# The input projection of a two-layer trunk on eight cores: token rows as quarter jobs ahead of the near-token blocks

### Which function is being tuned?

```python
m_l = jnp.split((s_lat @ w_mod[i] + b_mod[i])[:, None, :], 6, axis=-1)
hl = modulate(rmsnorm(xl, g_mix_pre[i]), m_l[0], m_l[1])      # h * (1 + scale) + shift
hc = modulate(rmsnorm(xc, g_mix_pre[i]), m_c[0], m_c[1])
qa, ka, va, qb, kb, vb, rb, z_fwd, z_bwd = jnp.split(h @ w_in, cuts, axis=-1)
z = z_low @ w2 + b;  log_a = jax.nn.log_sigmoid(z) / GLA_TAU
b = jnp.cumsum(blk(log_a), axis=2)                            # in chunks of 64 tokens
kc * jnp.exp(b_last - b);  qt = blk(q) * jnp.exp(b);  kt = kc * jnp.exp(-b)
```

### What was edited?

The job list is reordered: the first na_query block and the two query blocks come before the low jobs, then 24 quarter jobs for the token rows (each set by half of the tokens and half of the contraction, `part`), then the other three na_query and four gate blocks. A set's PSUM halves stay open over its two parts. Weight chunks pass through two places instead of four double ones for the rows. The far decays stand at the first four row jobs, the near ones at every second job from the sixth. Modulation product 2 is issued before the slice loop, product 3 after its first slice. Near stores count on semaphores of their own, and SP stores the gate blocks at the end.

```diff
-A_JOBS = [("z", 0), ("key", 0), ("key", 1)] + [("low", n) for n in range(LOW)] + [("query", c) for c in range(KW // P)] \
-    + [("na_query", c) for c in range(NAW // P)] + [("gate", c) for c in range(VW // P)]
-KV_JOBS = [("rows", (s, h)) for s in range(SETS) for h in range(2)]
-P_JOBS = A_JOBS + KV_JOBS
+P_JOBS = [("z", 0), ("key", 0), ("key", 1), ("query", 0), ("query", 1), ("na_query", 0)] + [("low", n) for n in range(LOW)] \
+    + [("rows", (s, part, half)) for s in range(SETS) for part in range(2) for half in range(2)] \
+    + [("na_query", c) for c in range(1, NAW // P)] + [("gate", c) for c in range(VW // P)]
+KV_STORED = FIRST_ROWS + 4 * (2 * NAW // SET_COLS) - 1
...
-    far_at = {7: [0, 1], 8: [2, 3]}
-    near_at = {9 + n: n for n in range(LOW)}
+    far_at = {FIRST_ROWS + n: n for n in range(LOW)}
+    near_at = {FIRST_ROWS + LOW + 1 + 2 * n: n for n in range(LOW)}
...
+    place_of = [(0, 1, 2, 0, 1)[c] if c < 5 else (c + 1) % 2 for c in range(C)]
+    for c in range(3, C):
+        split_at.setdefault(max(last_job[before_in_place[c]] + 1, 2), []).append(c)
...
 @block.sync
+                for j in stored_jobs:
+                    if kind[j] == "gate":
+                        store(sp, j)
+                sp.wait_ge(gate_stored, 16 * (VW // P))
...
 @block.scalar
                 mod_copy(0)
                 mod_copy(1)
                 split(0)
+                mod_copy(2)
+                high(0)
                 split(1)
-                high(0)
+                high(1)
+                mod_copy(3)
+                for d in range(2, KD):
+                    high(d)
                 split(2)
-                high(1)
-                mod_copy(2)
-                high(2)
-                mod_copy(3)
-                for d in range(3, KD):
-                    high(d)
...
 @block.tensor
+                pe.wait_ge(root_s, 1)
+                mod_products(0)
                 pe.wait_ge(rstd, 1)
...
                 mod_turns(1)
+                mod_products(2)
+                mod_turns(2)
                 pe.wait_ge(root_s, 2)
                 for K in range(KD):
...
+                    if K == 0:
+                        mod_products(3)
                     if K == 1:
-                        mod_products(2)
-                    if K == 2:
-                        mod_turns(2)
-                        mod_products(3)
-                    if K == 3:
                         mod_turns(3)
...
                     elif kind[j] == "rows":
-                            for K in range(KD):
-                                w = slice(K * SET_COLS, (K + 1) * SET_COLS)
+                            for k in range(KD // 2):
+                                K = part * KD // 2 + k
+                                w = slice(k * SET_COLS, (k + 1) * SET_COLS)
...
-                                                  start=(K == 0 and n == 0), stop=(K == KD - 1 and n == 2))
+                                                  start=(K == 0 and n == 0 and i % 2 == 0), stop=(K == KD - 1 and n == 2), skip_group_check=True)
...
 @block.vector
+                mod_sums(2)
                 normalise(2)
                 low_part(1)
-                low(2)
                 normalise(3)
                 low_part(2)
-                mod_sums(2)
-                low_part(3)
                 mod_sums(3)
                 derive(1)
+                low_part(3)
...
                 low_part(KD - 1)
+                low(2)
...
 @block.gpsimd
-                for j in stored_jobs:
...
+                    if j in store_no and kind[j] != "gate":
+                        store(pool, j)
+                    if j == KV_STORED:
                         gather_rows()
```

More of the change, by code:

```diff
@@ L1344 @@
 LOW = 2 * KW // P
-A_JOBS = [("z", 0), ("key", 0), ("key", 1)] + [("low", n) for n in range(LOW)] + [("query", c) for c in range(KW // P)] \
-    + [("na_query", c) for c in range(NAW // P)] + [("gate", c) for c in range(VW // P)]
 SETS, SET_COLS = 6, 256
 HALF_TILES = TOK // P // 2
-KV_JOBS = [("rows", (s, h)) for s in range(SETS) for h in range(2)]
-P_JOBS = A_JOBS + KV_JOBS
-CHUNKED = [j for j, (kind, _) in enumerate(A_JOBS) if kind != "low"]
+P_JOBS = [("z", 0), ("key", 0), ("key", 1), ("query", 0), ("query", 1), ("na_query", 0)] + [("low", n) for n in range(LOW)] \
+    + [("rows", (s, part, half)) for s in range(SETS) for part in range(2) for half in range(2)] \
+    + [("na_query", c) for c in range(1, NAW // P)] + [("gate", c) for c in range(VW // P)]
+FIRST_ROWS = next(j for j, (kind, _) in enumerate(P_JOBS) if kind == "rows")
+KV_STORED = FIRST_ROWS + 4 * (2 * NAW // SET_COLS) - 1
+IN_BLOCK = {"z": 0, "key": 1, "query": 1 + KW // P, "na_query": 1 + 2 * KW // P, "gate": 1 + 2 * KW // P + NAW // P}
+IN_BLOCKS = IN_BLOCK["gate"] + VW // P
+CHUNKS = [(j, IN_BLOCKS + 2 * what[0] + what[1] if kind == "rows" else IN_BLOCK[kind] + what)
+          for j, (kind, what) in enumerate(P_JOBS) if kind != "low" and (kind != "rows" or what[2] == 0)]
 def proj_stage(nc, net):
@@ L1358, in proj_stage @@
     kind = [k for k, _ in P_JOBS]
-    first_rows = len(A_JOBS)
     NEAR_SEGS = [(0, WIN_OFF, NEAR, 0), (512, WIN, CTXN, NEAR)]
     ALL_SEGS = [(s * 512, a, b - a, a) for s, (a, b, _) in enumerate(S_A)]
[L1363 to L1375, removed]
+    C = len(CHUNKS)
+    chunk_of = {j: c for c, (j, _) in enumerate(CHUNKS)}
+    chunk_of.update({j: chunk_of[j - 1] for j in range(J) if kind[j] == "rows" and P_JOBS[j][1][2]})
+    last_job = [max(j for j in chunk_of if chunk_of[j] == c) for c in range(C)]
+    place_of = [(0, 1, 2, 0, 1)[c] if c < 5 else (c + 1) % 2 for c in range(C)]
+    before_in_place = {c: max(x for x in range(c) if place_of[x] == place_of[c]) for c in range(3, C)}
+    split_at = {}
+    for c in range(3, C):
+        split_at.setdefault(max(last_job[before_in_place[c]] + 1, 2), []).append(c)
+    closes = [kind[j] in ("na_query", "gate") or (kind[j] == "rows" and P_JOBS[j][1][1] == 1) for j in range(J)]
+    stored_jobs = [j for j in range(J) if closes[j]]
     store_no = {j: m for m, j in enumerate(stored_jobs)}
+    POOL_STORES = sum(kind[j] != "gate" for j in stored_jobs)
     by_act = [kind[j] in ("z", "key", "low", "query") or (j in store_no and store_no[j] % 2 == 0) for j in range(J)]
     by_dve = [kind[j] == "low" or (j in store_no and store_no[j] % 2 == 1) for j in range(J)]
-    far_at = {7: [0, 1], 8: [2, 3]}
-    near_at = {9 + n: n for n in range(LOW)}
+    far_at = {FIRST_ROWS + n: n for n in range(LOW)}
+    near_at = {FIRST_ROWS + LOW + 1 + 2 * n: n for n in range(LOW)}
     with ExitStack() as ctx:
@@ L1403, in proj_stage @@
         in_cut = [[memr[:, at + o * 1024:at + (o + 1) * 1024] for o in range(2)] for at in cut_at]
-        set_cut = [[memr[:, LATE + (2 * r + o) * 2048:LATE + (2 * r + o + 1) * 2048] for o in range(2)] for r in range(2)]
         out = [out_mem[:, r * TOK:(r + 1) * TOK] for r in range(4)]
@@ L1438, in proj_stage @@
              "diff", "e3", "e2", "qt", "kd", "kt", "decs", "dec_outs"))
-        g_stored = net.g_stored
+        g_stored, near_stored = net.g_stored, net.near_stored
         stored, base = net.stored, [16 * n for n in net.stores]
-        net.stores = [n + len(range(r, len(stored_jobs), 4)) for r, n in enumerate(net.stores)]
+        net.stores = [n + len(range(r, POOL_STORES, 4)) for r, n in enumerate(net.stores)]
+        gate_stored = sem("gate_stored")
         def evacuated(eng, j):
@@ L1453, in cut_of @@
         def cut_of(c):
[L1454 to L1459, removed]
+            return in_cut[place_of[c]]
         def place_free(eng, c):
@@ L1464, in place_free, with store @@
                 eng.wait_ge(product, 2)
[L1465 to L1472, removed]
-        g_rows = lambda what, n: net.g_d[(what * LOW + n) * P:(what * LOW + n + 1) * P, :]
+            elif c >= 3:
+                eng.wait_ge(mm, last_job[before_in_place[c]] + 1)
+        g_rows = lambda what, n: net.g_d[(what * LOW + n) * P:(what * LOW + n + 1) * P, :]
+        def store(eng, j):
+            m = store_no[j]
+            src = out[m % 4]
+            if kind[j] == "rows":
+                s, _, half = P_JOBS[j][1]
+                d_, s_ = (net.kv_d, s) if s < 4 else (net.gv_d, s - 4)
+                dst = d_.rearrange("(t p) c -> p t c", p=P)[:, half * HALF_TILES:(half + 1) * HALF_TILES, s_ * SET_COLS:(s_ + 1) * SET_COLS]
+                src = src.rearrange("p (t c) -> p t c", c=SET_COLS)
+            else:
+                c = P_JOBS[j][1]
+                dst = (net.qa_d if kind[j] == "na_query" else net.r_d)[c * P:(c + 1) * P, :]
+                src = src[:, 0:T0]
+            evacuated(eng, j)
+            eng.dma_start(dst, src).then_inc(gate_stored if kind[j] == "gate" else stored[m % 4], 16)
         with nc.Block() as block:
@@ L1485, in load_chunk @@
                         sp.wait_ge(wlo, c - 2)
-                    sp.dma_start(raw[c % 3], net.w_p[c]).then_inc(w_in[c % 3], 16)
```

(77 more changed lines are left out.)

### What does the profiler show before the change?

One profiled execution on the slowest core, in us unless ns is written; L12 is line 12 of the kernel. 1 busy time (PEld: TensorE's weight loads), 2 busy tenths in 40 slices (PEclk: granted clock), 3 DMA queues, 4 the chain that ended last, 5 costly groups with the idle time before them and its releaser, 6 DMA issues. The chain is left out here.

```text
span 1689.5 us, 25724 instructions; the slowest of 8 cores (1670.6 to 1689.5 us)
## 1 busy us (share of the span) xinstructions
PE 1394.4 (83%) x10452; PEld 1274.0 (75%) x10452; DVE 733.8 (43%) x1446; ACT 553.2 (33%) x1039; POOL 276.6 (16%) x324
## 2 busy tenths in 40 slices
PE   3588699999487866967879999999998894777978
PEld 2466599998355654646769999999998894667977
DVE  3436731110234433463676444446436551643421
ACT  2235321110234431324444333334444441433310
POOL 0001420012100000211232111111334121311100
PEclk9787799999689987987889999999999898988989
DMA  9311362215857659737322222224554345615984
GB/s 304 106 38 35 121 207 84 76 57 164 246 162 215 176 148 310 217 133 245 117 70 93 79 82 84 84 84 126 178 159 142 124 153 149 194 36 188 313 280 148
DMA packets 110421, 250.35 MB, mean 148 GB/s; under 512 B 10976, under 2 KB 59520, under 8 KB 110176
## 3 DMA queue, kind: packets, MB, share of 16 engines
q1 hardware_dynamic: 78320, 184.31, 34.8%
q10 hardware_dynamic: 23920, 35.65, 7.3%
q0 software_dynamic: 8064, 28.75, 5.1%
HBM read 220.44 MB, written 28.24 MB: 147 GB/s over the span
## 5 line engine op out<-in xcount | busy, mean ns | idle before, releaser
L2864 PE MATMUL body_ps<-body_region,body_w_hi 128*128 128x388 f32 (+1 forms) x2496 | 530.1, 318 | 33.9 <-DVE body_region L2983 12.9
L2864 PEld LDWEIGHTS body_ps<-body_region,body_w_hi 128*128 128x128 f32 x2496 | 411.9, 194 | 39.1 <-DVE body_w_lo L2979 14.9
L2864 PE MATMUL body_ps<-body_region,body_w_lo 128*128 128x388 f32 (+1 forms) x1248 | 349.5, 317 | 0.0
L2864 PEld LDWEIGHTS body_ps<-body_region,body_w_lo 128*128 128x128 f32 x1248 | 221.8, 194 | 0.0
L2979 DVE TENSOR_TENSOR body_w_lo<-body_w_raw,body_w_hi 128x1024 fp32r<-128x1024 f32 (+1 forms) x124 | 150.9, 1219 | 107.6 <-ACT body_w_hi L2886 107.4
L1631 PE MATMUL proj_ps<-proj_mem 128*128 128x256 f32 (+2 forms) x696 | 133.9, 360 | 48.7 <-DVE proj_mem L1701 25.4
L1686 PE MATMUL proj_ps<-proj_mem 128*128 128x256 f32 x1440 | 173.0, 283 | 0.0
L1686 PEld LDWEIGHTS proj_ps<-proj_mem 128*128 128x128 f32 x1440 | 172.9, 192 | 0.0
L1631 PEld LDWEIGHTS proj_ps<-proj_mem 128*128 128x128 f32 x696 | 123.1, 217 | 61.0 <-issue 22.6
L2886 ACT ACTIVATE body_w_hi<-body_w_raw 128x1024 fp32r<-128x1024 f32 (+1 forms) x124 | 127.4, 1028 | 103.3 <-PE body_ps L2864 72.7
L3093 DVE SCALAR_TENSOR_TENSOR body_wide<-body_ps,pcol,body_wide 128x387 f32<-128x387 f32 (+1 forms) x176 | 87.1, 546 | 138.0 <-ACT body_wide L2959 137.5
(11 more groups left out here) (303 smaller groups left out, 1786.9 us busy)
## 6 DMA issues: line engine op xcount, KB each, us to landing
body_w_raw<-in_w_up SPq DMA_DIRECT2D x52, 512.0 KB, 3.5
ring<-in_w_up SPq DMA_DIRECT2D x44, 512.0 KB, 5.2
na_w_mod<-in_w_mod ACTq DMA_DIRECT2D x12, 1536.0 KB, 11.5
body_w_raw<-in_w_dn SPq DMA_DIRECT2D x32, 512.0 KB, 3.6
gla_w_mod<-in_w_mod ACTq DMA_DIRECT2D x10, 1536.0 KB, 9.2
proj_raw_mem<-in_w_p SPq DMA_DIRECT2D x25, 512.0 KB, 5.3
ring<-in_w_dn SPq DMA_DIRECT2D x16, 704.0 KB, 6.3
na_bias<-in_na_bias SPq DMA_DIRECT2D x8, 1280.0 KB, 16.2
```

The lines of the kernel that those rows point to most:

```text
L2864: m = pe.matmul(at(j, s), wt[n % CUTS][:, w], h[s][:, K, :], start=(K == 0 and i == 0), stop=(K == kt - 1 and i == 2))
```

### How fast was the old version?

| | |
|---|---|
| median of 3 runs | 1706.28 us (1693.11 to 1707.53) |
| profiled execution, span of the slowest core | 1689.5 us (its own time was not recorded apart from the span) |
| spans of the eight cores | 1670.6 to 1689.5 us |
| mean granted TensorE clock by core | 0.907 to 0.915 |
| PE busy | 1394.4 us (83%) |
| VectorE, ScalarE, GpSimd busy | 733.8, 553.2, 276.6 us |

### What happened to the run time?

The edit saved 3.6% of the run time.

| | before | after |
|---|---|---|
| median | 1706.28 us | 1637.43 us |
| ratio | | 0.9635, 95% interval 0.9588 to 0.9682 |
| profiled execution, its own time | | 1636.62 us |
| span of its slowest core | 1689.5 us | 1634.8 us |
| mean span of the eight cores | 1679.7 us | 1626.0 us |

The forecast was 1663 us (1646 to 1682). The kernel became faster, as forecast, but by more than the range allowed. One run in five of each kernel was slow (1739.69 and 1735.89 us) and is left out of the ratio, which is therefore not the quotient of the two medians (0.960). The last two lines of the table say where the time was gained: on the mean of the cores 55.0 us ahead of the attention stage and 53.7 us at the end, so that all that lies behind the stage's start adds up to 1.3 us.

What follows compares the result with a forecast made beforehand. PE sets the end, with holes from waits on ScalarE and VectorE; 15 + 28 + 3 = 46 us, less 3 us of stalls, gives 43 us: 1706 - 43 = 1663 us, 8 times in 10 between 1646 and 1682 us.

Steps and rivals of the forecast that it cites:

- The block over the input slices: Eight 128-row slices before the token projections: modulation products 2 and 3 issued earlier let PE leave about 15 us sooner.
- The seven near-token blocks: Near-token blocks at 162.75 to 245.24 us: moving scans to 24 quarter jobs saves 28 of 31.5 us of waits and slow blocks.
- Stalls between quarter jobs: Token rows: evacuations of the quarter jobs share engines with the scans, 3 us lost.
- The stated way to a slower kernel: Four near-key preparations, waiting for stores, each hold the next cut 12.94 us: 52 us return, 1715 us; slower by over 1% 0.03.
- The wait ahead of attention: The 10.27 us before attention may shrink by 3 us: smaller last stores, gather issued well before the end.
- the forecast 43: Whole change, between first token normalisation and attention: net gain 43 us, from 46 us less 3 us for stalls.

### Why the forecast missed, and what was right

**What bounds the kernel there.** The forecast said that PE sets the end of the projection but has holes, made by ScalarE and VectorE, whose instruction streams hold other work ahead of what PE needs next. That was right. The main cause of the measured gain is that the scans (the work of VectorE and ScalarE on the far and near decays and keys) no longer hold PE up. They left the seven near-token blocks, where PE needs a weight cut (the split of a weight chunk into its high and low part) every 7.3 us, for the token rows, where one is due every 14.4 us, and they are spread out there. Five kernels show it, core 0 of each:

| order of PE's jobs | scans | seven near-token blocks, us | token rows, us | sum |
|---|---|---|---|---|
| kernel before | at the near-token blocks, in one piece | 82.5 | 173.0 | 255.5 |
| near-token blocks first, quarter jobs | at the near-token blocks, in one piece | 78.0 | 173.0 | 251.0 |
| token rows first (as changed) | at the token rows, in one piece | 50.0 | 188.8 | 238.8 |
| near-token blocks first, quarter jobs | at the token rows, spread | 53.4 | 172.9 | 226.3 |
| changed kernel | at the token rows, spread | 50.0 | 175.4 | 225.4 |

Taking the scans away from the near-token blocks in one piece gives 12.2 us, and spreading them 13.4 us. Both steps together cost 25 us when they were undone with every job and cut kept in its place: 1663.5 us in the one run without a core at a lower clock (1675.9 us is the median of the compared runs), against 1638.9 us. Which of PE's jobs come first hardly matters: with the near-token blocks ahead the kernel took 1638.9 us, and the changed one 1637.4. Scans spread out among the near-token blocks were not run.

**The block over the input slices, forecast 15 us.** The issue of two modulation products earlier was to make the block 15 us shorter, and its size was right: the fifth slice begins at 78.06 instead of 93.49 us, 15.4 us. The way there was not quite the forecast one. VectorE's last piece of the block was ready at 86.8 us and not near 82: the third product, moved up, waits 5.59 us for its weights to land, ScalarE's copy and casts wait behind it, and the first slice begins at 58.05 instead of 52.39 us. What the forecast left out is the clock behind the hole. In the kernel before, PE ran at a granted clock of 0.54 from 94 to 100 us, just behind its hole of 6.52 us; in the kernel after, it was at 1.00 there, and the slices, key block and three near-token blocks that follow take 49.5 instead of 55.0 us. With the products alone moved, the four slices and the key block took 28.40 us instead of 31.10, the three near-token blocks 23.33 instead of 23.90, and the attention stage began 18.5 us earlier.

**The seven near-token blocks, forecast 28 of the 31.5 us above an undisturbed 51.** These are the last seven of ten; the forecast calls them those after the first, but three come before them. They take 50.0 instead of 82.5 us: 32.5 us. Holding back 3.5 us was the error; once no cut stood behind a scan, nothing of the excess was left. The block behind the wait of 12.94 us took 9.95 us, an undisturbed one 7.28; the granted clock was 0.50 from 176 to 180 us. The Trainium skill, TensorE: Matmul & The Clock Gate, section HAM oscillation, says that waits between batches of matmuls put the array back to the slow clock, and advises to arrange the loop so that it stays warm. The trace agrees.

**Stalls between quarter jobs, forecast 3 us lost.** The token rows lost 2.4 us on core 0 (172.96 us against 175.36), near the forecast, but that is luck, as the stalls did not come. With the same quarter jobs and the same spread scans, but the near-token blocks first, the token rows took 172.95 us. What the rows lose is the clock: the small decay products now stand right ahead of them instead of ahead of the near-token blocks, and PE comes out of them at 0.50. Core 0 of the changed kernel, with the granted clock as the third number from the end:

```profile
133.00:142.00 9.00, 8.95 (x13) 3.97 (x13) 3.10 (x2) 2.22 (x3) 0.00 (x0) 0.50 0.08 29
142.00:145.00 3.00, 3.00 (x14) 3.00 (x15) 1.55 (x1) 2.97 (x3) 0.00 (x0) 0.50 0.00 0
```

Another 0.44 us is idle time without a wait for another engine. The three near-token blocks that left this place gain 1.5 us by it (23.33 us behind the decay products; at 7.28 us each they would take 21.8). Core 3 lost 10.5 us in its token rows (183.5 us), most of it while a gather filled the DMA engines (last section). The stated way to a slower kernel, near-key preparations that hold the next cut, did not come: PE waited for no cut in the token rows. It was nearer than it looked, though. With the scans in one piece at the token rows PE waited 11.2 us for copies out of PSUM, and the kernel took 1651 to 1671 us.

**The wait ahead of attention, forecast 3 us shorter.** It is 6.4 us shorter on core 0, and for another reason. The forecast named smaller last stores and an earlier gather; with the same stores issued by GpSimd the wait is 9.25 us, with SP 3.83 us. The kernel's time shows none of that difference (1638.0 us with GpSimd, 1637.4 with SP); the mean span of the cores does (1629.1 and 1626.0 us).

**The step that failed most: the sum started from 1706 us, with nothing for what the profile did not show.** The rows came from an execution whose slowest core took 1689.5 us, about 15 us less than the median, and the forecast counted those 15 us as if the change could not touch them. In 15 later runs of the kernel before, with clocks listed by core, six took 1687.7 to 1692.0 us, with no core's mean clock below 0.905; in the nine others, 1698.6 to 1713.0 us, at least one pair of neighbouring cores had a mean clock of 0.893 to 0.902. In traces of three kernels that fell into this, the token rows of such a pair ran at a granted clock of 0.81 for 130 to 160 us. The changed kernel had it in none of its four compared runs (1636.6 to 1639.1 us). Between runs without it the change gains 1690.3 - 1637.3 = 53 us, 10 more than the forecast 43: the terms were too small. On core 0, where they add up to 57.4 us, it is 5.5 us for the clock left out, 4.5 us at the seven blocks and 3.4 us at the wait. The other 16 of the 69 us between the medians fit such pairs; the runs behind the 1706 us have no clocks on record, so this part is inferred. With the same 43 us taken from 1690 us the forecast would have read 1647 us. Why the pairs are gone after the change stays open (last section).

### What carries over to other kernels?

When one engine both prepares PE's next operand and does long side work in the same stream, ask of each piece of side work how soon PE needs what stands behind it, put the work where that distance is longest, and spread it out there; the order of PE's own jobs may not matter. Count the copies that free PSUM among what stands behind, not only the cuts, and count a hole of PE with the slow matmuls that follow it. Before subtracting a gain from a median, check that the profiled execution took the median's time; if it did not, part of the time lies in something the rows do not show.

### What did the runs show of the hardware?

**A pair of cores at 0.81.** Two stretches of token rows in the kernel with the modulation products alone, core 4 and then core 3, in the same execution. Behind the stretch and its length stand the busy times of PE, PE's weight loads, VectorE, ScalarE and GpSimd, then the granted clock, the DMA share and GB/s:

```profile
226.00:236.00 10.00, 10.00 (x77) 10.00 (x76) 2.03 (x3) 0.00 (x0) 0.54 (x1) 0.81 0.25 85
340.00:350.00 10.00, 10.00 (x78) 10.00 (x77) 1.23 (x1) 0.78 (x1) 0.86 (x1) 0.81 0.20 67
...
370.00:380.00 10.00, 10.00 (x86) 10.00 (x85) 1.23 (x1) 1.81 (x2) 7.01 (x7) 1.00 0.67 206
```

```profile
226.00:236.00 10.00, 10.00 (x84) 10.00 (x83) 2.03 (x3) 0.26 (x1) 0.54 (x1) 1.00 0.31 96
340.00:350.00 10.00, 10.00 (x85) 10.00 (x85) 2.62 (x2) 1.06 (x1) 0.87 (x1) 1.00 0.20 67
```

PE is busy throughout on both; core 4 gets through 78 matmuls where core 3 does 85, and its attention stage starts 17 us late. The clock reads 0.81 in each single microsecond from 250 to 259 us, so it is neither of the levels 0.5 and 1.0 and no mean of them over time that these windows resolve: 0.81 x 2.4 = 1.95 GHz. In the kernel with the scans back at the near-token blocks, cores 2, 3, 6 and 7 were at 0.81 from 225 to 355 us while cores 0, 1, 4 and 5 were at 1.00: pairs, on both dies. The Trainium skill, TensorE: Matmul & The Clock Gate, section Seeing it yourself, describes a peak-current limiter at 13/16 of the clock, 1.95 GHz, which takes a whole die once three of its cores run dense matmuls. The level agrees. The rest does not: here it takes pairs, and in the changed kernel all eight cores were busy with matmuls without a break at 1.00 from 170 to 270 us. The measurement decides.

Of the compared runs, such pairs appeared in 17 of 28 in the four kernels in whose profiled execution PE waits for VectorE at the near-token blocks or in the token rows for 7 us or more in all on every core, and in 1 of 15 in the four in which it waits there for 2.3 us at most. A further run of the reordered kernel with its modulation products put back, not among these, took 1685.10 us with four neighbouring cores at mean clocks of 0.883 to 0.901. That the holes bring it about fits these counts, but no run isolated it, and how they would do so stays open.

**PE held while a gather fills the DMA engines.** Core 3 of the changed kernel, timeline of PE at the gather of keys and values:

```profile
278.43 0.40 PE L1698 MATMUL proj_ps<-proj_mem 128*128 128x256 f32 x2 [2.28 <-issue]
280.19 0.28 PE L1698 MATMUL proj_ps<-proj_mem 128*128 128x256 f32 x1 [1.35 <-issue]
281.93 43.43 PE L1698 MATMUL proj_ps<-proj_mem 128*128 128x256 f32 x341 [1.47 <-issue]
```

and the queues of its DMA engines from 277 to 283 us:

```profile
q0 software_dynamic: 499, 1.80, 101.8%
```

PE sat idle 5.1 us with no semaphore to wait for, and in that stretch no packet of the instruction queue passed, only the gather; so it was on core 2, which idled 4.3 us. On core 1 one packet passed, and PE idled 1.96 us. On cores 0 and 4 to 7, where PE went on with at most 0.44 us of idle time, one did too. Core 4:

```profile
q0 software_dynamic: 386, 1.41, 84.3%
q1 hardware_dynamic: 62, 0.25, 15.9%
q8 instruction: 1, 0.02, 1.0%
```

This looks like instructions of PE that queue behind the gather. It was not tested. On core 3, the slowest, it is half of the 10.5 us lost in the token rows, and most of it with the slow matmuls behind it: the granted clock was 0.50 from 282 to 285 us, and 341 matmuls took 43.43 us, where at the rate of the 172.96 us for 1440 they take 41.0.

**A store by SP or by GpSimd.** With the gate stores given back to GpSimd, it was 8.0 us from the issue of the last one to the first attention matmul (366.96 to 374.99 us), and PE's whole wait was 9.25 us. With SP the whole wait from the last matmul on is 3.83 us. What the extra time goes into stays open.
